# A decoder step: later slots for part of the new tokens' attention, and two output projection pieces ahead of it

**Trace summary.** The page is one execution under the profiler, slowest core; times in us unless marked ns, Lnnn a source line. Parts: engine busy times, 40 slices in busy tenths (PEclk is TensorE's granted clock), DMA queues, the critical chain, the costliest instruction groups (busy, mean ns, idle before and its releaser), DMA issues.

```text
span 1932.5 us, 25754 instructions
## 1 busy us (share of the span) xinstructions
PE 1840.7 (95%) x10406; PEld 1492.5 (77%) x10406; DVE 730.0 (38%) x1631; ACT 545.9 (28%) x1230; POOL 495.5 (26%) x435
## 2 busy tenths in 40 slices
PE   7999999988999799999989999999999999999996
PEld 5888887855555477776768788888888888888885
DVE  5232211556766465556330353202321232223224
ACT  3311211367877644444320420000000000000002
POOL 3222122334444321222212332222222222222222
PEclk9999999979999899999989999999999999999999
DMA  4011232060000385767441101111111111111112
GB/s 140 22 44 50 69 69 65 2 200 6 4 4 7 128 302 208 277 208 251 158 164 44 45 23 44 44 44 44 44 43 36 41 43 41 40 43 44 44 56 88
DMA packets 117934, 156.01 MB, mean 81 GB/s; under 512 B 21792, under 2 KB 102344, under 8 KB 109560
## 3 DMA queue, kind: packets, MB, share of 16 engines
q1 hardware_dynamic: 108600, 87.25, 14.9%
q0 software_dynamic: 9216, 67.11, 9.8%
HBM read 143.11 MB, written 15.42 MB: 82 GB/s over the span
## 4 chain that ended last, share of the span: by engine, by line
PE 67%; DVE 4%; issue 4%; POOL 2%; DMA 2%; ACT 1%; POOLq 0%; DVEq 0%; ACTq 0%
PE PS L290 43%; PE PS L1957 7%; PE PS L1751 4%; PE PS L1766 4%; PE PS L1779 3%; DMA Z<-in_cache_nsa_kv,idx 2%; PE PS L1967 1%; POOL X L508 1%; PE PS L1975 1%; PE PS L2090 1%; PE PS L2125 1%; POOL Z L1611 1%; PE PS L2022 0%; DVE Z L2272 0%; PE PS L457 0%
## 5 line engine op out<-in xcount | busy, mean ns | idle before, releaser
L290 PE MATMUL PS<-Z,ring 128*128 128x258 f32 x1152 | 258.2, 380 | 0.0
L290 PEld LDWEIGHTS PS<-Z,ring 128*128 128x128 f32 x1152 | 218.0, 189 | 32.8
L2594 ACT ACTIVATE Z<-PS 128x516 f32<-128x516 f32 x80 | 48.1, 601 | 640.9 <-PE PS L290 640.9
L290 PE MATMUL PS<-hT,ring 128*128 128x258 f32 x960 | 215.4, 381 | 1.3 <-DVE hT L529 1.3
L290 PEld LDWEIGHTS PS<-hT,ring 128*128 128x128 f32 x960 | 181.3, 189 | 29.2 <-DVE hT L529 1.5
L248 POOL TENSOR_TENSOR Z<-ring 128x512 f32<-128x512 f32 x36 | 46.5, 1293 | 592.8 <-PE PS L290 586.3
L290 PE MATMUL PS<-Z 128*128 128x258 f32 x832 | 187.1, 380 | 1.3 <-ACT Z L2508 1.3
L2619 DVE TENSOR_TENSOR Z<-PS,Z 128x516 f32<-128x516 f32 x96 | 66.8, 696 | 312.0 <-PE PS L290 312.0
L290 PEld LDWEIGHTS PS<-Z 128*128 128x128 f32 x832 | 157.4, 189 | 25.1 <-issue 1.3
L290 PE MATMUL PS<-hT,Z 128*128 128x258 f32 x640 | 145.9, 380 | 0.0
L290 PEld LDWEIGHTS PS<-hT,Z 128*128 128x128 f32 x640 | 121.1, 189 | 18.4
(11 more groups left out here) (393 smaller groups left out, 2899.8 us busy)
## 6 DMA issues: line engine op xcount, KB each, us to landing
ring<-in_w_ff_up SPq DMA_DIRECT2D x32, 512.0 KB, 5.2
ring<-in_w_ff_down SPq DMA_DIRECT2D x32, 512.0 KB, 4.0
ring<-in_w_in SPq DMA_DIRECT2D x9, 1024.0 KB, 5.2
X<-in_x_prompt SPq DMA_DIRECT2D x8, 1024.0 KB, 8.2
srow<-in_state_nsa_win SPq DMA_DIRECT2D x16, 256.0 KB, 5.9
out_y_prompt<-X SPq DMA_DIRECT2D x8, 512.0 KB
out_win_sample<-in_state_nsa_win SPq DMA_DIRECT2D x1, 4088.0 KB
out_kv_prompt<-Z SPq DMA_DIRECT2D x8, 256.0 KB, 2.0
```

Source lines behind the costliest of these rows:

```text
L290: last = nc.tensor.matmul(M.PS[:, bank_of(M, n, e) + c, 0:CW], a[:, k, :], b[:, k, c * CW:(c + 1) * CW], start=e in (M1, M2, M5) and k == ...
L2594: nc.scalar.activation(halves(place(*tiles(n), e)), bank_view(M, n, e), ACT.Relu if e == M4 and kinds[n] == "up" else ACT.Copy).then_inc(s ...
```

**Starting point.**

| what | before |
|---|---|
| time, median of 3 (range) | 1930.23 us (1928.67 to 1932.1) |
| profiled execution: own time / span | 1934.2 us / 1932.5 us |
| PE busy, whole span | 1840.7 us (95%) |
| 751 to 826 us (one pair): PE busy, granted clock, DMA share | 71.42 of 75 us, 1.00, 0.68 |
| 826 to 902 us (the next): the same | 72.32 of 76 us, 1.00, 0.68 |
| 902 to 977 us (the last convolutions): the same | 65.33 of 75 us, 0.93, 0.55 |
| 977 to 997 us (the last pair's end): the same | 19.39 of 20 us, 0.85, 0.01 |

**Reference program.**

```python
kc = compress(rows[:, :, 0], *cmp_k)        # two convolutions over the cached rows, then gelu, then w2
vc = compress(rows[:, :, 1], *cmp_v)
o_cmp, p_cmp = cmp_attend(qg, pos, kc, vc, slopes)          # softmax over 255 compressed rows
idx, ok = select_blocks(p_cmp, pos, P + Tn)                 # the 16 best blocks of 64 rows
o_slc = sel_attend(qg, pos, idx, ok, blocks_k, blocks_v, slopes)   # masked softmax over the chosen blocks
o_win = win_attend(qg, pos, wrows[:, :, 0], wrows[:, :, 1], k_pos, slopes)
y = jnp.concatenate([y_gla, y_nsa], axis=-1) @ w_out        # the output projection
```

**Modification.** The mask and the maxima of the chosen blocks and the window, their way through TensorE, the exponentials and the weights stand one slot later (offsets 28 to 31 become 29 to 32); the transpose of the probabilities and all behind it keep their slots. ScalarE's gelus and VectorE's combinations of the convolutions' products (`odd_outputs`, `even_outputs`) come first in their slots, ahead of the copies and transposes of that slot. Of the eight output projection pieces two, the second half of the second product (M2, contraction tiles 2 and 3, PSUM banks 4 and 5), move to slots 139 and 140, ahead of `compressed_values` of the last sequence in slot 140; the other six keep slots 143 to 148, where before all eight took slots 143 to 150.

```diff
--- before.py
+++ after.py
@@ -1869,7 +1869,7 @@
         return M.PS[:, v if kind is VV else int(kind is WV), 0:256].rearrange("p (h n) -> p h n", h=2)
 
     LAST = 16 * (B - 1) + 41
-    CONV, OUT = 11, 4
+    CONV, OUT = 11, (0, 1, 4, 5, 6, 7, 8, 9)
     X = mix_views(M)
 
     def sequences(tau, off):
@@ -2114,18 +2114,20 @@
 
         def output_piece(i):
 
-            e, h, b = (M1, 0, X.h11) if i < 4 else (M2, 1, X.h21)
+            e, k = ((M2, 2), (M2, 3), (M1, 0), (M1, 1), (M1, 2), (M1, 3), (M2, 0), (M2, 1))[i]
+            h, b = (0, X.h11) if e == M1 else (1, X.h21)
+            first_of, last_of = ((0, 3) if e == M1 else (2, 1))
             if i == 0:
                 X.st.wait_loaded(pe, 0)
+                pe.wait_ge(sev, B)
+            if i == 2:
                 pe.wait_ge(back[0], 32)
                 pe.wait_ge(gel, 4 * B)
-                pe.wait_ge(sev, B)
-            k = i % 4
             for c in range(2):
                 last = nc.tensor.matmul(M.PS[:, bank_of(M, 0, e) + c, 0:CW], pair_slot(M, 0)[:, KQ * h + k, 0:P],
-                                        b[:, k, c * CW:(c + 1) * CW], start=(k == 0), stop=(k == KQ - 1),
+                                        b[:, k, c * CW:(c + 1) * CW], start=(k == first_of), stop=(k == last_of),
                                         skip_group_check=True)
-            if k == KQ - 1:
+            if k == last_of:
                 last.then_inc(X.st.prod, 1)
 
         pe.wait_ge(S("y_moved"), M.all_units)
@@ -2133,8 +2135,9 @@
             b, i = divmod(tau - CONV, 16)
             if 0 <= b < B:
                 conv_piece(b, i)
-            if 0 <= tau - CONV - 16 * B - OUT < 8:
-                output_piece(tau - CONV - 16 * B - OUT)
+            for piece, off in enumerate(OUT):
+                if tau == CONV + 16 * B + off:
+                    output_piece(piece)
             if group(tau) is not None:
                 turn(*group(tau))
             for off, what in ((8, lambda b: scores(b, 0)), (16, lambda b: scores(b, 1)), (13, window_keys),
@@ -2142,8 +2145,8 @@
                               (28, compressed_values)):
                 if sequences(tau, off) is not None:
                     what(sequences(tau, off))
-            for off, what in ((10, new_scores), (26, group_sum), (28, spread_mask), (29, turn_compressed),
-                              (29, turn_maxima), (30, turn_back), (31, sums), (33, turn_probs), (34, turn_probs_window),
+            for off, what in ((10, new_scores), (26, group_sum), (29, spread_mask), (30, turn_compressed),
+                              (30, turn_maxima), (31, turn_back), (32, sums), (33, turn_probs), (34, turn_probs_window),
                               (35, values), (38, outputs)):
                 if pairs(tau, off) is not None:
                     what(pairs(tau, off))
@@ -2240,20 +2243,20 @@
             last.then_inc(tact, 1)
 
         for tau in range(LAST):
+            for off, v, par in ((19, 0, 1), (22, 0, 0), (25, 1, 1), (27, 1, 0)):
+                if sequences(tau, off) is not None:
+                    gelu(sequences(tau, off), v, par)
             if tau >= 2 and group(tau - 2) is not None:
                 copy_values(*group(tau - 2))
             if group(tau) is not None:
                 move_keys(*group(tau))
-            for off, v, par in ((19, 0, 1), (22, 0, 0), (25, 1, 1), (27, 1, 0)):
-                if sequences(tau, off) is not None:
-                    gelu(sequences(tau, off), v, par)
             for off, v in ((14, 0), (17, 1)):
                 if sequences(tau, off) is not None:
                     move_first(sequences(tau, off), v)
             for off, what in ((13, move_window_keys), (23, move_compressed_keys), (28, move_compressed_values)):
                 if sequences(tau, off) is not None:
                     what(sequences(tau, off))
-            for off, what in ((24, exp_compressed), (29, move_compressed_probs), (30, exps), (33, move_probs),
+            for off, what in ((24, exp_compressed), (30, move_compressed_probs), (31, exps), (33, move_probs),
                               (34, move_probs_window), (36, move_values), (38, store)):
                 if pairs(tau, off) is not None:
                     what(pairs(tau, off))
@@ -2398,6 +2401,9 @@
         dve.wait_ge(S("pv_group"), M.all_groups)
         nc.vector.memset(pc[:, NCS:256], 0.0)
         for tau in range(LAST):
+            for off, what, v in ((19, odd_outputs, 0), (22, even_outputs, 0), (25, odd_outputs, 1), (27, even_outputs, 1)):
+                if sequences(tau, off) is not None:
+                    what(sequences(tau, off), v)
             if tau == 8:
                 sum_taps()
             if group(tau) is not None:
@@ -2405,15 +2411,12 @@
             for off, c in ((12, 0), (13, 1), (14, 2), (16, 3)):
                 if sequences(tau, off) is not None:
                     sum_blocks(sequences(tau, off), c)
-            for off, what, v in ((19, odd_outputs, 0), (22, even_outputs, 0), (25, odd_outputs, 1), (27, even_outputs, 1)):
-                if sequences(tau, off) is not None:
-                    what(sequences(tau, off), v)
             for off, what in ((15, move_window_scores), (24, move_compressed_scores)):
                 if sequences(tau, off) is not None:
                     what(sequences(tau, off))
             for off, what in ((9, lambda p: move_scores(p, 0)), (17, lambda p: move_scores(p, 1)), (10, move_new_scores),
-                              (24, max_compressed), (25, importance), (26, select), (28, mask), (29, maxima),
-                              (30, negate), (31, weights)):
+                              (24, max_compressed), (25, importance), (26, select), (29, mask), (30, maxima),
+                              (31, negate), (32, weights)):
                 if pairs(tau, off) is not None:
                     what(pairs(tau, off))
         for i in range(2):
```

**Effect.** The edit hardly moved the run time (+0.41%).

The changed kernel took 1941.76 us (median of 12 runs, 1936.92 to 1947.47) against 1932.57 us before in the same comparison (12 runs, 1928.67 to 1942.76). The ratio is 1.0041, with a 95% interval of 1.0029 to 1.0052: slower, by about 8 us (1932.57 x 0.0041); the two medians lie 9.2 us apart. The profiled execution took 1943.3 us with a span of 1941.6 us, 9.1 us above the 1932.5 of before.

A forecast was written before the change was run, and what follows sets the result against it. TensorE was taken to bound the stage, busy 72 of every 75 us during the convolutions; 1.9 (pieces) + 1.5 (clock) + 2 (middle) = 5.4 us off 1930.23 gave 1924.8 us, range 1920.0 to 1929.5.

The forecast's parts named there:

- The third stays, since the mask moves along with its reader: In the three earlier pairs, TensorE's waits for the maxima, 1.3 us together, were to remain unchanged.
- The middle of the stage as a gain of 2 us: In the three earlier pairs, shorter waits for gelus and negatives: 2 us counted of 5, because gathers go out later.
- The gains counted there: In the three earlier pairs, gelu waits of 2.5 us removed and most of about 3 us for the maxima's negatives.
- The way to the other side: Gelus delay value copies about 1 us; eight sequences lose 1 us each, 3 won at the end: 1935; slower, chance 0.07.
- The prediction's sign that the buffers have no slack: TensorE already waits 10.9 us for gathered rows; the three gather buffers were said to have no slack left.
- The end as a gain of 3.4 us, of which 1.9 for the two pieces: At the stage's end, two output pieces fill the gelu wait, 1.9 us off, plus 1.5 us for the clock.
- The part counted for the clock: At the stage's end, TensorE busy through the gelu wait regains part of the clock: 1.5 us of about 4.

**Why the prediction was wrong.**

The prediction expected 5.4 us off, 1924.8 us. The changed kernel took 1941.76 us against 1932.57 before in the same comparison (ratio 1.0041), about 8 us slower.

**The main cause of the loss** is two parts of the change that meet in slot 29: ScalarE's gelus in front of the buffer copies, which make the gathered rows of that slot late, and the mask moved from slot 28 to slot 29, where it stands on VectorE behind the transpose and the sum of just these rows. With the mask alone put back the kernel took 0.9985 of the time before, with the gelus alone put back 0.9975. Neither part makes it alone: gelus and combinations first without the later slots gave 1.0009, the later slots and pieces without the new order 0.9981. Both together would be 0.9990 if they only added up. A slot is one place in a list that every engine walks in its own program order, and two sequences, a pair, are masked together. A kernel with mask and gelus both put back was not run.

The place shows it too. In slot 29 of the three pairs TensorE waited 1.4 us in all for rows and maxima before, 2.3 us with gelus and combinations first alone, 4.0 us with the later slots and pieces alone, and 9.9 us with both, where adding up gives 4.9 us. The wait for the maxima in the second pair, before, with the later slots and pieces alone, and with the gelus alone put back:

```profile
825.50 0.27 PE L2055 MATMUL PS<-ident,misc 128*2 128x128 f32 x1 [0.45 <-DVE misc L2376]
```

```profile
830.81 0.27 PE L2055 MATMUL PS<-ident,misc 128*2 128x128 f32 x1 [1.33 <-DVE misc L2379]
```

```profile
828.81 0.27 PE L2055 MATMUL PS<-ident,misc 128*2 128x128 f32 x1 [1.67 <-DVE misc L2379]
```

In the changed kernel it is 2.23 us, on top of a wait of 1.15 us for the rows.

The first half, the late rows, is read on ScalarE and GpSimd in slot 25 of the second pair. Before:

```profile
813.69 1.25 DVE L2272 STREAM_TRANSPOSE Z<-Z 128x1024 f32<-128x1024 f32 x1
813.75 0.51 ACT L2202 ACTIVATE misc<-misc 16x255 f32<-16x255 f32 x1 [2.27 <-DVE misc L2343]
...
814.26 0.61 ACT L2158 ACTIVATE X<-Z 128x512 f32<-128x512 f32 x1
...
815.37 1.28 ACT L2177 ACT_TABLE_LOAD   x1
...
815.63 0.94 POOL L1490 DMA_INDIRECT Z<-in_cache_nsa_kv,idx  x1 [6.30 <-DVE Z L2272]
```

And after:

```profile
817.26 0.51 ACT L2205 ACTIVATE misc<-misc 16x255 f32<-16x255 f32 x1 [2.27 <-DVE misc L2346]
...
817.88 1.28 ACT L2180 ACT_TABLE_LOAD   x1
...
819.17 0.53 ACT L2180 ACTIVATE srow<-srow,misc 128x254 f32<-128x254 f32 x1
819.60 0.61 ACT L2161 ACTIVATE X<-Z 128x512 f32<-128x512 f32 x1
...
820.97 0.94 POOL L1490 DMA_INDIRECT Z<-in_cache_nsa_kv,idx  x1 [9.27 <-ACT X L2161]
```

Before, the value copy starts 0.51 us after the exponential, and the next gather goes out 1.88 us after it. After, a table load of 1.28 us and the gelu stand between: copy at 2.34 us, gather at 3.71 us, both 1.83 us later. In both kernels the gather goes out 0.76 us after the copy's end, so the copy sets it. The row of before names VectorE's transpose (813.69) because that ended last, by 0.07 us; the gather needs only the transpose of two slots earlier. The Trainium skill, page "ScalarE: Activation LUTs", section "What ACT_TABLE_LOAD costs", gives about 1283 ns for the load; the trace agrees with 1.28 us.

The second half is that gather's landing in the changed kernel (VectorE and TensorE):

```profile
827.09 1.25 DVE L2275 STREAM_TRANSPOSE Z<-Z 128x1024 f32<-128x1024 f32 x1 [1.98 <-DMA Z<-in_cache_nsa_kv,idx]
...
827.11 0.66 PE L1967 MATMUL PS<-ident,Z 128*128 128x128 f32 x4 [1.15 <-DMA Z<-in_cache_nsa_kv,idx]
...
828.26 1.18 DVE L2285 TENSOR_TENSOR hT<-Z 128x1024 f32<-128x1024 f32 x1
829.36 0.18 DVE L2369 TENSOR_TENSOR misc<-PS,misc 128x32 f32<-128x32 f32 x1
829.58 1.29 DVE L2375 TENSOR_TENSOR Z<-Z,misc 128x512 f32<-128x512 f32 x2
830.91 1.22 DVE L2377 TENSOR_REDUCE misc<-Z 128x1 f32<-128x1025 f32 x1
...
832.04 0.28 DVE L2379 TENSOR_REDUCE misc<-misc 128x1 f32<-128x129 f32 x1
...
832.38 0.27 PE L2055 MATMUL PS<-ident,misc 128*2 128x128 f32 x1 [2.23 <-DVE misc L2379]
```

VectorE idles 1.98 us for the rows, transposes and sums them (2.4 us), and only then masks (3.0 us), while TensorE waits 1.15 us for the rows and 2.23 us more for the maxima. In slot 28 the mask filled VectorE's idle time. The same 2.23 us stand in all three pairs; the wait for the rows is 1.20, 1.15 and 0.85 us.

Over the three pairs the waits of TensorE from 700 to 960 us were, before:

```profile
PE PS L2059 <- DVE Z L2381: 3.4, 3, 1.1
...
PE PS L2022 <- ACT srow L2177: 2.5, 3, 0.8
PE PS L1967 <- DMA Z<-in_cache_nsa_kv,idx: 1.9, 1, 1.9
PE PS L2055 <- DVE misc L2376: 1.4, 3, 0.5
...
```

And after:

```profile
PE PS L1967 <- DMA Z<-in_cache_nsa_kv,idx: 8.4, 8, 2.2
PE PS L2055 <- DVE misc L2379: 6.7, 3, 2.2
...
```

Point by point:

- **"The third stays, since the mask moves along with its reader"**, said of the wait for the maxima, is the step that failed. It put this wait at no change: it looked at mask and reader and not at what else stands in the new slot on VectorE. In the three pairs the wait was 1.4 us before and 6.7 us after. It did not stay even with the old order of gelus and combinations (4.0 us); the late rows made it longer.
- **The middle of the stage as a gain of 2 us.** It was a loss of 9.6 us from the first to the last convolution (287.1 to 296.7 us; of the six kernels with one part alone or one part put back five took 284.0 to 289.1 us (289.1 in the execution with later slots and pieces alone, the longest of its twelve), and the one with the gelus first alone 309.1). TensorE's waits from 700 to 960 us add up to 12.5 us before (3.4 + 2.7 + 2.5 + 1.9 + 1.4 + 0.6) and 18.6 us after (8.4 + 6.7 + 2.6 + 0.9): 6.1 us of it. The granted clock is the likely rest: from 905 to 945 us it was 0.87 against 0.96, and 40 us times 0.09 is 3.6 us. That share belongs to these two executions and was not isolated. Another estimate comes from all runs: the mean granted clock was 0.9758 in the changed kernel's 12 runs and 0.9777 in 52 runs of the kernel before. Among those 52 a clock lower by 0.001 goes with about 1.1 us more, so an estimated 2 us of the loss go with the clock; about 5 us remain at the same clock. The gains counted there did come: 2.5 us for the gelus and 3.4 for the negatives are gone from the list.
- **The way to the other side**, gelus that delay the value copies by about a microsecond with no slack in the buffers and a loss of 1 us in each of eight sequences, had the late copies right (1.83 us), but not the place or the price. With gelus and combinations in front and the mask in its old slot, TensorE waited 5.4 us more for rows, and shorter waits for gelus, maxima and negatives paid for it: the time was 1.0009 of before. The loss came only where the mask queued behind the late rows, in three pairs. The prediction's sign that the buffers have no slack, TensorE's 10.9 us of waits for rows, was also misread: all but 1.9 us of them lie before 700 us, at the start of the stage.
- **The end as a gain of 3.4 us, of which 1.9 for the two pieces.** The end got 1.9 us shorter in the profiled executions (31.2 to 29.3 us). The part counted for the clock did not come: the granted clock was 0.65 from 985 to 995 us, a stretch that holds both levels, 1.2 and 2.4 GHz, after TensorE had been busy 5.95 of the 10 us before it. The projection then began low: its first 16 matmuls took 6.11 us against 3.73, so that from its first matmul to the end of the span it is 937.3 us against 934.8. That took back 2.5 us in these two executions. It is not shown to be the work of the change: with the gelus alone put back, and so the same end, those 16 matmuls took 3.72 us, and with gelus and combinations first alone, and so the end of before, 5.10 us. The 1.9 us of the end itself hold up: in the four kernels with the two pieces ahead it took 26.9 to 29.3 us, in the four without 30.2 to 31.8.

The four stretches add up: the stage began 1.1 us earlier, convolutions +9.6, end -1.9, from the projection on +2.5, together the 9.1 us between the two spans. The first and the last of them differ between executions without the change: the stage began between 674.8 and 680.6 us in the eight kernels profiled.

**What to carry to other kernels.**

A step moved one slot later comes behind all that its engine does first in the new slot: here that alone made the wait for the maxima 1.3 us a pair instead of 0.5, and 2.23 us once the rows ahead of it were late. Before moving a step, list what that engine does in the slot and what each of those waits for. An operation that gives a buffer back to a gather can be on the gather's path even where its engine is 28% busy: here a table load and a gelu put ahead of it delayed the next gather by 1.83 us, about their own length. Late gathers can hide in the total when other waits get shorter by as much (13.1 us against 12.5 with gelus and combinations first alone). And two moves that are harmless each by itself can cost together, so that they have to be timed together and apart.

**What the runs showed of the hardware.**

The gelu's place ahead of the buffer copies, on an engine (ScalarE) that is 28% busy, cost 20 us of 1933 (ratio 1.0102) when VectorE's combinations stood behind the transposes; with the combinations in front too the two moves together cost nothing measurable (1.0009). The granted clock after like waits was not alike: in the changed kernel waits of 1.20, 1.15 and 0.85 us for rows, each followed by one of 2.23 us for the maxima, came in the three pairs, and the granted clock was 1.00 from 751 to 826 us and from 826 to 902 us, but 0.87 from 905 to 945 us. From 910.7 to 917.5 us, soon after the third of these pairs of waits, it was 0.54, and six convolution matmuls that took 1.54 us at 917.52 took 2.93 us at 912.81.
